# A hybrid encoder block on one core: a 4-byte constant allocated behind three large buffers instead of ahead of them

**Profiler page.** The page is one execution under the profiler, slowest core; times in us unless marked ns, Lnnn a source line. Parts: engine busy times, 40 slices in busy tenths (PEclk is TensorE's granted clock), DMA queues, the critical chain, the costliest instruction groups (busy, mean ns, idle before and its releaser), DMA issues.

```text
span 1216.4 us, 14183 instructions
## 1 busy us (share of the span) xinstructions
PE 1163.0 (96%) x6145; PEld 594.5 (49%) x6145; DVE 249.1 (20%) x511; ACT 269.5 (22%) x579; POOL 206.1 (17%) x89
## 2 busy tenths in 40 slices
PE   8999999999999999999999999998999999999996
PEld 7888877898433433333343333333333333333332
DVE  4046132233411121111111211111111111111112
ACT  6457577445210110101011100100000000001001
POOL 5874766785000000000000000000000000000000
PEclk9999999999999999999999999999999999999999
DMA  9654544699999999999999999999999999999995
GB/s 328 215 166 133 180 156 151 224 367 369 403 429 426 427 433 436 410 437 431 430 430 433 432 433 433 431 432 430 434 432 432 431 431 431 430 430 431 433 429 216
DMA packets 61848, 455.15 MB, mean 374 GB/s; under 512 B 5097, under 2 KB 33673, under 8 KB 43480
## 3 DMA queue, kind: packets, MB, share of 16 engines
q1 hardware_dynamic: 61784, 454.22, 90.5%
HBM read 453.13 MB, written 1.07 MB: 373 GB/s over the span
## 4 chain that ended last, share of the span: by engine, by line
PE 66%; DMA 30%; ACT 1%; DVE 1%; issue 1%; POOL 0%; SPq 0%; DVEq 0%; ACTq 0%; POOLq 0%
PE ps L582 63%; DMA arena<-in_expert_w_gate_up 26%; DMA arena<-in_expert_w_down 3%; PE ps L895 1%; PE ps L637 1%; PE ps L889 1%; DMA arena<-in_w_mem_kv 1%; POOL w_parts L571 0%; ACT arena L1097 0%; ACT arena L1087 0%; ACT L1111 0%; ACT w_parts L1067 0%; DVE x_normed L1553 0%; PE ps L633 0%; PE ps L702 0%
## 5 line engine op out<-in xcount | busy, mean ns | idle before, releaser
L582 PE MATMUL ps<-arena,gathered_T 128*64 128x512 f32 x2034 | 469.4, 609 | 32.1 <-DMA arena<-in_expert_w_gate_up 32.1
L582 PE MATMUL ps<-arena 128*64 128x512 f32 (+6 forms) x1490 | 316.4, 562 | 3.6 <-issue 2.3
L582 PEld LDWEIGHTS ps<-arena,gathered_T 128*64 128x64 f32 x2034 | 144.0, 139 | 297.0 <-issue 269.9
L582 PEld LDWEIGHTS ps<-arena 128*64 128x64 f32 (+3 forms) x1490 | 113.3, 149 | 196.3 <-issue 193.7
L571 POOL TENSOR_TENSOR w_parts<-arena,w_parts 128x1024 fp32r<-128x1024 f32 x42 | 101.9, 2447 | 45.4 <-ACT w_parts L1067 35.6
L571 POOL TENSOR_TENSOR w_parts_odd<-arena,w_parts_odd 128x1024 fp32r<-128x1024 f32 x38 | 90.7, 2411 | 41.6 <-ACT w_parts_odd L1067 41.6
L1220 ACT COPY arena<-ps 128x256 f32<-128x256 f32 x32 | 11.9, 372 | 351.6 <-PE ps L889 351.6
L1497 DVE TENSOR_SCALAR arena<-arena 128x128 f32<-128x128 f32 x64 | 19.3, 345 | 308.3 <-PE ps L889 308.3
L1503 DVE TENSOR_SCALAR arena<-ps 128x512 f32<-128x512 f32 x32 | 22.1, 692 | 274.0 <-PE ps L582 274.0
L1211 ACT ACTIVATE gathered_T<-ps,g_cols 128x128 f32<-128x128 f32 x128 | 36.5, 367 | 171.6 <-PE ps L582 171.6
L582 PEld LDWEIGHTS ps<-arena,x_normed 128*128 128x128 f32 x512 | 59.5, 191 | 24.8 <-issue 24.3
(11 more groups left out here) (186 smaller groups left out, 747.7 us busy)
## 6 DMA issues: line engine op xcount, KB each, us to landing
arena<-in_expert_w_gate_up SPq DMA_DIRECT2D x53, 4096.0 KB, 38.4
arena<-in_expert_w_down SPq DMA_DIRECT2D x62, 2048.0 KB, 38.6
arena<-in_expert_w_gate_up SPq DMA_DIRECT2D x20, 2048.0 KB, 12.2
arena<-in_w_in SPq DMA_DIRECT2D x29, 1024.0 KB, 5.1
arena<-in_w_out SPq DMA_DIRECT2D x4, 1024.0 KB, 9.7
arena<-in_expert_w_down SPq DMA_DIRECT2D x4, 1024.0 KB, 39.8
arena<-in_w_mem_kv SPq DMA_DIRECT2D x3, 1024.0 KB, 11.2
arena<-in_w_branch_a SPq DMA_DIRECT2D x2, 1024.0 KB, 5.3
```

The lines of the kernel that those rows point to most:

```text
L582: return nc.tensor.matmul(out, lhsT, rhs, start=start, stop=stop, **kw)
```

**Old kernel.**

| | before |
|---|---|
| time, median of 3 | 1217.43 us |
| profiled execution, its span | 1216.4 us (its own time is not listed beside it) |
| PE busy | 1163.0 us (96%) |
| DVE, ACT, POOL busy | 249.1, 269.5, 206.1 us |
| DMA moved | 455.15 MB, 374 GB/s over the span |
| chain that ended last | PE 66%, DMA 30% (DMA of gate and up weights alone 26%) |

**Task.**

```python
h = rms_norm(x, attn_norm_g)
proj = h @ w_in                       # q, k, v of two local attentions, q of the memory heads, 3 gates
m = rms_norm(mem, mem_norm_g)
mk, mv = jnp.split(m @ w_mem_kv, 2, axis=-1)
y_a = neighbourhood_attention(qa, ka, va, na_rpb) @ w_branch_a
y_b = dilated_mixture(qb, kb, vb, t5_rel_bias) @ w_branch_b
y_c = memory_attention(qc, mk, mv) @ w_branch_c
merged = gates[:, :, 0] * y_a + gates[:, :, 1] * y_b + gates[:, :, 2] * y_c
x = x + merged @ w_out
h = rms_norm(x, ffn_norm_g)
# moe_ffn: the top 4 of 32 experts of each token
gu = xb @ w_gu[e] + b_gu[e]           # 1024 x 2048 weights
g = jnp.minimum(gu[:, :D_FF], 7.0)
u = jnp.clip(gu[:, D_FF:], -7.0, 7.0)
a = (u + 1.0) * (g * jax.nn.sigmoid(1.702 * g))
y = a @ w_dn[e] + b_dn[e]             # 1024 x 1024 weights, summed over the experts with their weights
return rms_norm(x + y, final_norm_g)
```

**Patch.**

`eps` is allocated after `h_T_parts` instead of ahead of `x_tokens`. `x_tokens`, `x_normed` and `h_T_parts` with all that is laid over it (`late_parts`, `gathered_T`, `bias_raw`, `bias_parts`) then begin 32 bytes lower in each partition, at a multiple of 64 bytes. `until_ranked` and what follows it, the arena included, stay where they were.

```diff
         g_cols = sb("g_cols", [P, 4 * KC])
-        eps = sb("eps", [P, 1])
         x = sb("x_tokens", [P, T, D])
         xn = sb("x_normed", [P, T, D])
         hHL = sb("h_T_parts", [P, 2, KC, S], F32R)
         h_at = nc.sbuf_base - 2 * KC * S * 4
+        assert h_at % 64 == 0
+        eps = sb("eps", [P, 1])
         until_ranked = sb("until_ranked", [P, 512])
```

**After the run.** About level: a run takes 0.14% more time than it did.

The changed kernel took 1218.79 us (median of 21 runs, 1216.65 to 1221.8), the kernel before, run beside it, 1217.12 us (21 runs, 1215.12 to 1219.12). The ratio is 1.0014, with a 95% interval of 1.0008 to 1.0020: slower by 0.14%, or 1.7 us. The runs of the two kernels overlap, but the interval does not reach 1.

The account below looks back on a forecast made before the run. The prediction took the weight stream on the DMA engines to bound the kernel from 240 us to the experts' end. With 0 from TensorE and 0 to -0.4 us from transfers, 1217.43 became 1217.2 us, range 1214.0 to 1219.5 us.

Parts of the forecast that it names:

- the sum: Whole kernel: 0 from TensorE, 0 to -0.4 us from the transfers, so 1217.43 goes to about 1217.2 us.
- the way to a slower kernel that was named: Expert stream: readers of `gathered_T` and stream writes collide, half a per cent off the rate, 1222 us; slower by over 0.2%: 0.09.
- the weight stream is what counts: From 240 us to the experts' end: DMA always busy, 419 then 431 GB/s; only an earlier or faster stream gains.
- the front's matmuls give 0: Front: 256-column matmuls with shifted `h_T_parts` take 282 ns, with unmoved `merged_T_parts` 285 ns, so the old address costs nothing.
- the experts' matmuls would not matter: Experts: eight matmuls moving `x_tokens` take 605 ns, like 609 ns from the arena; any `gathered_T` effect stays inside a DMA-bound stage.
- The other reason: Experts: any address effect of `gathered_T` as stationary operand stays inside a stage that the DMA bounds; no size given.
- the shifted loads: Lent transfers: 0 to -0.4 us; a real gain of the `x_tokens` loads possible, some 3 us at most; faster by over 0.2%: 0.15.
- The two lent transfers: Expert stream: 1024 and 512 KB landing at shifted addresses, 3.6 us of work at 431 GB/s; a tenth off would be 0.4 us.

**Why the prediction had the wrong sign.**

The main cause of the slower time is a change of TensorE's pace in the front. `h_T_parts` moved from 32 bytes past a multiple of 64 to a multiple of 64, where the arena, which holds the other operand of its matmuls, already was. With both operands alike modulo 64, matmuls of 256 columns start every 120 ns, where they had started every 117 to 118 ns; those of 512 columns start every 227 ns instead of 234 to 235. There are 1008 of the first kind and 240 of the second, so by the mean paces the losses (2.62 us) outweigh the gain (1.27 us) by 1.35 us, of the 1.7 us between the medians of the two kernels. With the buffer of `h_T_parts` alone moved, the experts opened 1.37 us later than with `x_tokens` and `x_normed` alone moved, at full clock in both fronts. With the 256-column products computed four times over, old and changed addresses lay 7.2 us apart by medians, 8.3 by means, where the paces gave 8.5.

The forecast of 1217.2 us came with a range of 1214.0 to 1219.5 us, and the measured 1218.79 us lies in it. That is luck: nothing in the sum made the kernel slower, and the way to a slower kernel that was named did not occur.

Point by point:

- That from 240 us on the weight stream is what counts, so that only a longer or shorter front, or a change of the stream's rate, matters: the outcome fits, the reason only in part. The experts opened 2.14 us later in the profiled execution, the stream kept 431 GB/s, and its last transfer landed 1.76 us later (1189.59 against 1187.83 us). But from the opening of the experts up to 695 us the chain of waits of the kernel before runs through TensorE's matmuls, and through long weight transfers only behind that.
- That the front's matmuls give 0: this step failed. The prediction put products with `h_T_parts`, 282 ns, beside products with `merged_T_parts`, 285 ns, and read "no penalty to remove". The 3 ns were the answer, with the other sign: the old address was the quicker one, and a change that makes `h_T_parts` like `merged_T_parts` in its address gives its products the 285 ns. A thousand matmuls on the engine that bounds the front make 3 us of that. The prediction looked for a cost of the old address and never priced the loss of an advantage. The row of 512 columns, 399 ns with `h_T_parts` against 395 with `attention_parts`, would have given the gain: 240 x 4 ns, about 1 us, and so a sum of +2 us.
- That the row of 282 ns shows matmuls that stream `h_T_parts`, and that of 285 ns matmuls that stream `merged_T_parts`: misread. In both the weights move and the named buffer is the stationary operand; the group that streams `h_T_parts` went from 280 to 284 ns.
- That the experts' matmuls would not matter: held, because their pace did not change. The mean duration of those that read `gathered_T` went from 609 to 607 ns, pieces of 80 matmuls took 16.02 us in both, and the changed kernel lagged by 2.14 us when the experts opened and by 2.10 us when, at 688 us in its trace, the last piece of matmuls ahead of the long weight transfers began. The other reason, that the DMA bounds this stage and would hide a change, was not put to the test. In the chain of waits, the kernel before and then the changed one:

```profile
338.06 16.02 PE ps L582 x80
```

```profile
340.18 16.02 PE ps L583 x80
```

- That the shifted loads would give 0 to 0.4 us, or at most some 3 us: no gain showed, though 0.4 us would be inside the scatter. With `x_tokens` and `x_normed` alone moved the ratio to the kernel before was 0.9998 (0.9988 to 1.0008). The two lent transfers landed later in the changed kernel, in 8.7 and 8.6 us against 7.2 and 6.9, but in 7.2 and 6.9 us again, at the same new addresses, when only the arena was shifted by 32 bytes.
- The slower way that was named, readers of `gathered_T` in the way of the stream's writes, did not occur: the rate is the same, 431 GB/s. The Trainium skill's page "SBUF — State Buffer", section "🔬 SBUF: two separate sides", says that engine ports and DMA ports are disjoint and can't contend; this comparison agrees, at 431 and 431 GB/s.

The Trainium skill's page "SBUF — State Buffer", section "A bandwidth-pool intuition that's wrong (but worth ruling out)", gives weight loads a second, independent read port beside the moving operand's. By that alone one operand's address would not matter to the other, and the change would be worth 0 us. The measurement decides otherwise: with the arena shifted by 32 bytes as well, so that neither buffer was at a multiple of 64, the 120 and 227 ns stayed, and with the arena alone shifted against the changed kernel, the 117 and 234 ns came back.

Two things stay open. What in the memory or in the engine makes the pace depend on the two addresses, and why in opposite senses for 256 and 512 columns, no trace shows. And of the 2.14 us in the profiled pair 0.60 us lie, net, in two pieces of which one held a stretch at 1.2 GHz in the kernel before (at 15 us) and the other in the changed kernel (at 95 us). With half of the change alone, either half, the front had no such stretch. With the arena shifted by 32 bytes, the old and the new place of `h_T_parts` both had it (granted clock 0.80 and 0.81 from 10 to 15 us, 0.67 and 0.66 from 95 to 100 us), though their paces differ. So its place varies, and no run shows that it follows the two addresses.

**What to carry to other kernels.**

Before an address is made tidier, look up which operands meet in the matmuls of the bounding stage, and compare groups of equal form whose operands lie alike and unlike: a difference of 1 to 3% between two rows is an effect to be priced, with its sign, and multiplied by the count. A change can cost time by taking an accidental advantage away, so ask of each moved buffer what it does better where it is. For an effect below the scatter of the runs, the chain's pieces with equal counts and a version with the suspected work multiplied say more than the times.

**What the runs showed of the hardware.**

- The pace of fp32r matmuls with 128 x 128 weights hangs on the two SBUF operands' addresses relative to each other modulo 64 bytes: 120 ns alike and 117 to 118 ns 32 bytes apart for 256 columns, 227 ns alike and 234 to 235 ns apart for 512. Only these two phases were tried. The experts' fp32 matmuls do not show it: 80 of them, of which 48 read `gathered_T` or `x_normed`, took 16.02 us before and after both buffers moved.
- With the ring 32 bytes past a multiple of 64 the weight stream ran at 429 GB/s and not 431, and the two kernels with it were 0.5% slower, by 6.2 and 7.5 us; the packets were as many, 61848.
